# Gated delta rule: full-size products placed between the 32-block joins, and the turned blocks copied by ScalarE

## What was changed

Three things move. The first join's 192 small matmuls (`T32` 0) now have one full-size matmul after each group of 12: the 16 of the four RL jobs that used to follow the join. The second join (`T32` 1) has 8 full-size matmuls in the same way, those of KQ for the last chunk; KQ for the chunk before it now runs ahead of the second join, where all KQ used to follow it. The copies of the turned blocks into `turned` (four, 32 partitions each) go from VectorE, ahead of the first join's copies out, to ScalarE, after the four exponentials of RL. The ring of banks for this stage has another order, so the second join takes two banks of the first join and two of RL.

```diff
--- before.py
+++ after.py
@@ -358,7 +358,7 @@
 
 
         banks = [stack.enter_context(nc.psum_tensor(f"bank{n}", [P, T], F32))[:] for n in range(8)]
-        RINGS = {"work": (2, 3, 4, 5, 6), "side": (7, 1), "att": (2, 3, 4, 5, 6, 1), "out": (7,), "late": (0, 7, 1), "gdn": (2, 3, 4, 5), "extra": (0, 7, 1, 6), "core": (2, 3, 4, 5, 6, 7, 1, 0)}
+        RINGS = {"work": (2, 3, 4, 5, 6), "side": (7, 1), "att": (2, 3, 4, 5, 6, 1), "out": (7,), "late": (0, 7, 1), "gdn": (2, 3, 4, 5), "extra": (0, 7, 1, 6), "core": (2, 3, 4, 5, 1, 6, 0, 7)}
         taken = {ring: 0 for ring in RINGS}
         used = [0] * 8
         turn_of = {}
@@ -629,12 +629,14 @@
             groups = [g for g in scan_groups(s) if d is None or g[0] == d]
             return [(kind, s) + g for kind in kinds for g in groups]
 
+        BESIDE_JOIN = [[("RL", c, 0, hq) for c in range(LAT_CHUNK, CHUNKS) for hq in range(2)],
+                       [("KQ", CHUNKS - 1, hq) for hq in range(2)]]
+
         def core_jobs():
 
-            jobs = [("T32", 0)]
-            jobs += [("RL", c, 0, hq) for c in range(LAT_CHUNK, CHUNKS) for hq in range(2)]
-            jobs += [("T32", 1)]
-            jobs += [("KQ", c, hq) for c in range(LAT_CHUNK, CHUNKS) for hq in range(2)]
+            jobs = [("T32", 0)] + BESIDE_JOIN[0]
+            jobs += [("KQ", LAT_CHUNK, hq) for hq in range(2)]
+            jobs += [("T32", 1)] + BESIDE_JOIN[1]
             jobs += [("Z64", c) for c in range(2)]
             jobs += [("RL", c, 1, hq) for c in range(LAT_CHUNK, CHUNKS) for hq in range(2)]
             jobs += [("T64", 0), ("Z64", 2), ("T64", 1), ("Z64", 3)]
@@ -698,10 +700,33 @@
                         if n == 2 * GH - 1:
                             finish(m, job)
 
+            whole_dst = {}
+
+            def whole_product(job, i):
+
+                c, hq = job[1], job[-1]
+                if i == 0:
+                    if job[0] == "KQ":
+                        pe.wait_ge(q_silu, GH)
+                    whole_dst[job] = take(job, "core")
+                dst = whole_dst[job][:, i * P:(i + 1) * P]
+                if job[0] == "RL":
+                    d = job[2]
+                    g = 2 * d + hq
+                    m = nc.tensor.matmul(dst, pick(g, d * GH + 4 * hq + i), cumT[32 * g:32 * g + 32, tokens(c)],
+                                         start=True, stop=True)
+                else:
+                    h = 4 * hq + i
+                    m = nc.tensor.matmul(dst, k_fm[:, h, tokens(c)], q_fm[:, h, lat_tokens(c)], start=True, stop=True)
+                if i == 3:
+                    finish(m, job)
+
             def join_32(half, ring):
 
                 jobs = [("T32", d, half, q) for d, q in FOUR]
                 dsts = [take(job, ring) for job in jobs]
+                beside = [(job, i) for job in BESIDE_JOIN[half] for i in range(4)]
+                every = 2 * GH // len(beside)
                 for n in range(2 * GH):
                     u = 2 * GH * half + n
                     cols = slice(n * BLOCK, (n + 1) * BLOCK)
@@ -716,6 +741,8 @@
                                              start=True, stop=True)
                         if n == 2 * GH - 1:
                             finish(m, job)
+                    if n % every == every - 1:
+                        whole_product(*beside[n // every])
 
             def join_halves(half, ring="core"):
 
@@ -768,8 +795,6 @@
                 if n in (JOIN_AT, JOIN_AT + 1):
                     pe.wait_ge(inverse_in, 2)
                     off_diagonal(n - JOIN_AT)
-                if n == JOIN_AT + 2:
-                    join_halves(0, "extra")
 
             def level_64(kind, c):
                 dsts = [take((kind, d, c), "core") for d in range(2)]
@@ -789,8 +814,8 @@
 
             for job in core_jobs():
                 kind = job[0]
-                if kind == "T32" and job[1]:
-                    join_halves(job[1], "core")
+                if kind == "T32":
+                    join_halves(job[1], "core" if job[1] else "extra")
                 elif kind == "Z64":
                     pe.wait_ge(diagonal_ready, 4)
                     pe.wait_ge(cleared, 1)
@@ -802,23 +827,9 @@
                     for d in range(2):
                         wait_evacuated(pe, ("Z64", d, job[1]))
                     level_64("T64", job[1])
-                elif kind == "RL":
-                    c, d, hq = job[1:]
-                    dst = take(job, "core")
-                    g = 2 * d + hq
+                elif kind in ("RL", "KQ") and job not in BESIDE_JOIN[0] + BESIDE_JOIN[1]:
                     for i in range(4):
-                        m = nc.tensor.matmul(dst[:, i * P:(i + 1) * P], pick(g, d * GH + 4 * hq + i),
-                                             cumT[32 * g:32 * g + 32, tokens(c)], start=True, stop=True)
-                    finish(m, job)
-                elif kind == "KQ":
-                    c, hq = job[1:]
-                    pe.wait_ge(q_silu, GH)
-                    dst = take(job, "core")
-                    for i in range(4):
-                        h = 4 * hq + i
-                        m = nc.tensor.matmul(dst[:, i * P:(i + 1) * P], k_fm[:, h, tokens(c)], q_fm[:, h, lat_tokens(c)],
-                                             start=True, stop=True)
-                    finish(m, job)
+                        whole_product(job, i)
                 elif kind in ("KS", "VN", "S", "O"):
                     s, d, hq = job[1:]
                     c = scan_chunk(d, s)
@@ -884,6 +895,15 @@
                 last = nc.scalar.activation(gram[d][rows(b), :, rows(b)], inverses[d][rows(b), :, :], ACT.Copy)
             last.then_inc(diagonal_ready, 1)
 
+        def turned_on(act, d):
+
+            act.wait_ge(turned_in, d + 1)
+            for half in range(2):
+                part = rows(2 * d + half)
+                last = nc.scalar.activation(turned[part, :, rows(half)], turned_blocks[d][part, :, :], ACT.Copy)
+            if d:
+                last.then_inc(turned_ready, 1)
+
         def off_diagonals_out(act, half):
 
             for d, q in [(d, q) for q in range(2) for d in range(2)]:
@@ -1015,6 +1035,9 @@
                     wait_product(act, job)
                     ins = nc.scalar.activation(q_dec[d][hq][:, :, lat_tokens(c)], units(bank(job)), ACT.Exp)
                     release(ins, job)
+                    if job == BESIDE_JOIN[0][-1]:
+                        for side in range(2):
+                            turned_on(act, side)
                 elif kind == "VN":
                     s, d, hq = job[1:]
                     c = scan_chunk(d, s)
@@ -1121,15 +1144,6 @@
                 a, half = ((3, 0) if d else (0, 1))
                 nc.vector.memset(turned[rows(a), :, rows(half)], 0.0)
 
-            def turned_on(d):
-
-                dve.wait_ge(turned_in, d + 1)
-                for half in range(2):
-                    part = rows(2 * d + half)
-                    last = nc.vector.tensor_copy(turned[part, :, rows(half)], turned_blocks[d][part, :, :])
-                if d:
-                    last.then_inc(turned_ready, 1)
-
             def inverse_back():
 
                 dve.wait_ge(inverse_in, 2)
@@ -1225,8 +1239,6 @@
                     turn_scale(n - INVERSE_AT - 1)
                 if n in (INVERSE_AT + 2, INVERSE_AT + 3):
                     turn_out(n - INVERSE_AT - 2)
-                if n in (JOIN_AT + 1, JOIN_AT + 2):
-                    turned_on(n - JOIN_AT - 1)
             inverse_back()
 
             for job in core_jobs():
```

## What the kernel has to compute

```python
gcum = jnp.cumsum(gc, axis=-1)
decay = jnp.where(tril, jnp.exp(jnp.where(tril, diff, 0.0)), 0.0)
m = jnp.where(strict, jnp.einsum('nbhid,nbhjd->nbhij', kb, kc) * decay, 0.0)
tmat = lax.linalg.triangular_solve(eye + m, eye, left_side=True, lower=True, unit_diagonal=True)
u = jnp.einsum('nbhij,nbhjd->nbhid', tmat, vb)
w = jnp.einsum('nbhij,nbhjd->nbhid', tmat, kb * jnp.exp(gcum)[..., None])
def step(S, xs):
    attn = jnp.einsum('bhid,bhjd->bhij', q_i, k_i) * dec_i
    v_new = u_i - jnp.einsum('bhid,bhde->bhie', w_i, S)
    o = (jnp.einsum('bhid,bhde->bhie', q_i * jnp.exp(g_i)[..., None], S)
         + jnp.einsum('bhij,bhje->bhie', attn, v_new))
    S = S * jnp.exp(g_last)[..., None, None] + jnp.einsum('bhid,bhie->bhde', k_i * ..., v_new)
    return S, o
```

## Where the time went without the edit

| what | value |
|---|---|
| median of 3 runs | 1230.65 us (1228.9 to 1231.52) |
| profiled execution, its own time | 1229.24 us |
| its span in the trace | 1227.5 us |
| mean granted TensorE clock | 0.983 of full speed |
| busy share of TensorE, VectorE, ScalarE | 96%, 50%, 46% |
| chain of waits, TensorE's share of the span | 81% |

### Profiler output for the unedited kernel

The page is one execution under the profiler, slowest core; times in us unless marked ns, Lnnn a source line. Parts: engine busy times, 40 slices in busy tenths (PEclk is TensorE's granted clock), DMA queues, the critical chain, the costliest instruction groups (busy, mean ns, idle before and its releaser), DMA issues.

```text
span 1227.5 us, 18416 instructions
## 1 busy us (share of the span) xinstructions
PE 1173.6 (96%) x7329; PEld 934.3 (76%) x7329; DVE 619.8 (50%) x1013; ACT 568.2 (46%) x1089; POOL 121.2 (10%) x117
## 2 busy tenths in 40 slices
PE   6899989999999999999999889999989998999997
PEld 3577745469997777778888648788879976888886
DVE  2532258764742322332222276489986535666653
ACT  2622246774652223232222274856355535766642
POOL 0030320110010111011000000010015100111100
PEclk9899999999999999999999989999979998999999
DMA  9754656651334434334333452234203041766661
GB/s 342 225 163 143 186 171 239 210 138 33 106 101 123 137 121 130 118 108 116 95 95 98 147 140 77 69 78 114 68 20 87 2 120 53 211 184 188 187 189 69
DMA packets 222896, 159.56 MB, mean 130 GB/s; under 512 B 14795, under 2 KB 191325, under 8 KB 222813
## 3 DMA queue, kind: packets, MB, share of 16 engines
q1 hardware_dynamic: 222032, 158.11, 43.2%
q10 hardware_dynamic: 780, 0.29, 0.1%
HBM read 157.33 MB, written 1.05 MB: 129 GB/s over the span
## 4 chain that ended last, share of the span: by engine, by line
PE 81%; DVE 8%; ACT 6%; issue 2%; DMA 1%; SPq 1%; POOL 0%; DVEq 0%; ACTq 0%; POOLq 0%
PE bank L1458 42%; PE bank L1469 6%; PE bank L1690 5%; PE bank L1470 3%; PE bank L1445 2%; PE bank L1619 2%; PE bank L1762 2%; PE bank L1516 1%; PE bank L1547 1%; PE bank L1772 1%; DVE blocks L1095 1%; PE bank L1566 1%; DVE outer L1093 1%; PE bank L853 1%; DMA w_raw<-in_ada_w 1%
## 5 line engine op out<-in xcount | busy, mean ns | idle before, releaser
L1458 PE MATMUL bank<-h_both,w_hi 128*128 128x512 f32 (+1 forms) x1184 | 358.2, 385 | 0.1
L2181 DVE TENSOR_TENSOR w_lo<-w_raw,w_hi 128x1024 fp32r<-128x1024 f32 (+1 forms) x152 | 190.4, 1253 | 222.5 <-ACT w_hi L1849 221.5
L1458 PE MATMUL bank<-h_both,w_lo 128*128 128x512 f32 (+1 forms) x688 | 254.5, 370 | 0.0
L1458 PEld LDWEIGHTS bank<-h_both,w_hi 128*128 128x128 f32 x1184 | 217.6, 188 | 48.1 <-issue 6.1
L1849 ACT ACTIVATE w_hi<-w_raw 128x1024 fp32r<-128x1024 f32 (+1 forms) x152 | 157.8, 1038 | 76.4 <-PE bank L1458 52.8
L1458 PEld LDWEIGHTS bank<-h_both,w_lo 128*128 128x128 f32 x688 | 129.7, 188 | 22.4
L1470 PE MATMUL bank<-h_both,w_lo 128*128 128x256 f32 x308 | 86.5, 281 | 0.0
L1469 PE MATMUL bank<-h_both,w_hi 128*128 128x512 f32 x231 | 83.0, 398 | 1.4 <-DVE h_both L2238 1.0
L1458 PE MATMUL bank<-act_hi,w_hi 128*128 128x512 f32 x176 | 68.5, 389 | 0.0
L1458 PE MATMUL bank<-act_lo,w_hi 128*128 128x512 f32 x176 | 68.5, 389 | 0.0
L1458 PE MATMUL bank<-act_hi,w_lo 128*128 128x512 f32 x176 | 68.5, 389 | 0.0
(11 more groups left out here) (326 smaller groups left out, 2004.4 us busy)
## 6 DMA issues: line engine op xcount, KB each, us to landing
w_raw<-in_ada_w SPq DMA_DIRECT2D x96, 512.0 KB, 5.3
w_raw<-in_ffn_w_gate_up SPq DMA_DIRECT2D x88, 512.0 KB, 3.8
w_raw<-in_ffn_w_down SPq DMA_DIRECT2D x38, 512.0 KB, 3.9
w_raw<-in_gdn_w_in SPq DMA_DIRECT2D x32, 512.0 KB, 4.0
w_raw<-in_attn_w_in SPq DMA_DIRECT2D x14, 512.0 KB, 4.0
w_raw<-in_gdn_w_out SPq DMA_DIRECT2D x8, 512.0 KB, 5.4
w_raw<-in_ffn_w_down SPq DMA_DIRECT2D x8, 384.0 KB, 3.3
w_raw<-in_attn_w_in SPq DMA_DIRECT2D x8, 256.0 KB, 3.6
```

The lines of the kernel that those rows point to most:

```text
L1458: m = nc.tensor.matmul(dst, stationary(a, k), moving(b, k), start=(first and k == kk[0] and a == b == 0), stop=(last and k == kk[-1] and a ...
L2181: nc.vector.tensor_tensor(w_lo[where[key] % N_RAW][:, 0:tiles, 0:w], raw_slot(key)[:, 0:tiles, 0:w], w_hi[hi_slot(m)][:, 0:tiles, 0:w].bit ...
```

## Forecast, written ahead of the run

TensorE, short of work from 904.0 to 927.1 us, was the bound: joins, copies, Z64, last RL and bank waits summed to 923.7 us, 3.4 us gained. It took 3.1 us: 1227.5 us, range 1224.3 to 1230.2.

## Measured

The kernel now needs 0.82% more time.

The changed kernel takes 1239.84 us (1239.31 to 1240.95), the kernel before 1229.97 us beside it: ratio 1.0082, 95% interval 1.0066 to 1.0098, slower by 9.9 us. Its profiled execution took 1239.51 us, the span is 1237.8 us.

The account below looks back on a forecast made before the run.

Parts of the forecast that it names:

- the size of the interleaved join: First join with RL inside: its own 2.1 us plus 2.74 us of RL at full clock, ending near 908.8 us.
- If the clock holds: Condition on the whole sum; if the clock falls while TensorE waits for first-join copies, 1 to 2 us of gain remain.
- What the second join handed on: After the second join ends at 916.5 us: Z64 and last RL 4.8 us, bank waits 2.4 us, to 923.7.
- the 2.77 us of turned copies: VectorE, rid of 2.77 us ahead of the first join's copies, ends those copies at 912.9 us instead of 914.3.
- the forecast 3.1 us: Gain taken for the whole kernel, from 3.4 us summed up to the last RL product and passed to the end.
- The gap of 2.00 us in the first join: TensorE gap that no engine explains, before the clock falls to 0.50; if it stays, 1 to 2 us of gain remain.
- The 4.05 us of the chain for RL: First four RL jobs at the 0.50 clock level, said to take 4.05 us against 2.74 us at full clock.
- KQ's 5.57 us: All KQ, said to run at clock 0.50; a quarter of 5.57 us was taken for half of KQ at twice the clock.
- The rival named for the slower side: KQ ahead of the second join waits for VectorE's banks, gap stays, clock falls longer: about 1233.5 us; slower had chance 0.07.

## Looking back

### Why the prediction was wrong

**The main cause.** The kernel lost 9.9 us because single full-size products stand between the 32x32 products of the joins. Each such turn of TensorE costs about 0.28 us at full clock; at half clock a group of 6 small products and one full-size one took 0.99 us instead of 0.62. With the products put behind the joins and all else of the change kept, the kernel took 1230.29 us, ratio 1.0005 to the kernel before (0.9996 to 1.0015); with the kernel before and only the products placed between, 1242.81 us, ratio 1.011. With the same products in lumps of four it took 1229.96 us, ratio 1.0002, so it is the number of turns and not the stay inside the joins that costs. An estimate: 24 turns at 0.28 us are 6.7 us, and the rest of the 9.9 is in line with the longer time at half clock (below). The Trainium skill's page "TensorEngine Tiling (Array Packing)", section "Key Properties", says that a change of the tiling mode drains the engine. The traces agree in so far as a group of 6 small products and one full-size one took 0.62 us, against 1.63 / 4 = 0.41 us for the same products in lumps of four, with a quarter of the turns; that a drain is what fills the difference, no run here separates.

**The step that failed: the size of the interleaved join.** The prediction added the first join's own 2.1 us and 2.74 us of RL at the full-clock rate, to end near 908.8 us. That rate is of RL products back to back, which overlap one another. Between small products each cost 0.41 us and the groups 0.62 us at full clock and 0.99 us at half: the join took 13.0 us (904.71 to 917.7), not 4.8. The second join was sized in the same way, at 3.6 us with half of KQ; it took 5.6 us, from 922.28 to 927.88. The half of KQ that went ahead of it stood at nothing in the sum, as if hidden under VectorE's copies; it took 3.75 us at half clock and held up the second join until 922.28 us, 1.2 us after those copies had ended (921.13).

**"If the clock holds."** It did not, in any of the kernels. Full-size products between the small ones kept TensorE busy for 5.00 of 5 us from 905 to 910 us, and the granted clock still fell to 0.50 near 909.7 us, against 906.9 before and 908.5 with the products behind the joins. With only the first join interleaved, the profiled execution had the fall near 907.4 us under the same instructions, so the time of the fall differs between executions of the same code. A busy TensorE in the profile was no assurance of 2.4 GHz here. Over the stretch from the first join to the scan the mean granted clock was 0.72 after (36.9 us) and 0.74 before (26.6 us): about 20.7 us at 1.2 GHz instead of 13.8. A rough estimate from these (waits do not shrink with the clock): at full clock throughout the stretch would take 26.6 us after and 19.7 before, so some 6.9 of its 10.3 us more would be there at any clock, and some 3.4 are the longer time at half clock.

**What the second join handed on.** The prediction allowed 7.2 us from the end of the second join to the last RL product, of which 2.4 us were waits for banks; it took 8.75 us (927.88 to 936.63), and the clock fell again: it was 0.50 from 935 to 940 us, where the products behind RL ran. From the start of VectorE's copies at 927.86 us the scan's first product took 13.7 us, where it took 8.2 us from the end of KQ before. Before, KQ's 5.6 us behind the second join gave VectorE time for its copies; after, half of KQ stood inside that join. Turning the second join alone back (KQ's last half behind it, the first join still interleaved) gave 1233.26 us, ratio 1.0037: some 6 of the 9.9 us hang on the second join, though it has 8 of the 24 turns. The place of KQ alone is not what makes them: with the kernel before and only the interleaving added, KQ for the last chunk stood behind the second join for 4.14 us, and the loss was 13.4 us. How the 6 us divide between the turns, the missing cover and the second fall of the clock was not taken apart.

**VectorE's copies.** That the 2.77 us of turned copies stood ahead of the first join's copies out was right, but ridding VectorE of them bought nothing here: it then stood idle for 9.02 us, waiting for the join. On ScalarE they took 4.26 us and ended at 922.6 us, 14 us before T64 first needs them, so they did no harm either. This is read from the trace; no run has that part alone.

**The gain that was forecast.** With the products behind the joins, the rest of the change could still have brought part of the forecast 3.1 us, and it brought none (ratio 1.0005). The gap of 2.00 us in the first join stayed, RL ran at half clock for 5.06 us as before, KQ took 3.71 + 2.14 = 5.85 us with a gap of 1.06 us in it, against 5.57 before. Two rows were also misread. The 4.05 us of the chain for RL hold 27 of its 32 records, since the chain passes to VectorE at 912.16 us; the last RL product ended near 913.2. And KQ's 5.57 us were not all at half clock: their mean granted clock was 0.66. Half of KQ takes 3.71 us at half clock, so the 1.4 us that the sum gave it at full clock were too few; 1.9 would follow from that.

**The rival named for the slower side** (KQ waits for banks, the gap stays, the clock falls for longer, 1233.5 us) had the sign but mostly not the cause. The clock was low for longer, as it said. But the gap went away, KQ ahead of the second join waited 0.84 us for a bank, and it stands there in the kernel with the products behind the joins too, at no loss.

### What to carry to other kernels

Put work of one tile shape in one run on TensorE, and fill gaps with lumps of another shape, not with single products: four at a time cost nothing measurable here, one at a time cost 0.28 us per turn at full clock and delayed what waited for the joins. A rate that was read from a stream of like matmuls did not hold outside it here; before mixing kinds, look for a place in the trace where they already alternate and take the spacing of starts there. A filler that is moved to an earlier gap leaves its old place open, so see first what it covered.

### What was not expected of the hardware

- One full-size fp32 product took 0.41 us of the chain between 32x32 products, and four in a row 1.08 us, so each further one in the row 0.22 us. RL products (32 rows) and KQ products (128 rows) behaved alike: 0.41 and 0.42 us alone at full clock, 0.72 and 0.72 us at half.
- The granted clock fell while the profile showed TensorE busy without a break, in the stretch of alternating products (5.00 of 5 us busy from 905 to 910 us, the fall near 909.7).
- The gap of 2.00 us in the first join, which no engine explains, goes away when full-size products stand among the small ones, singly or in lumps of four, and stays when they stand behind. Lumps of four so won about 1.5 us in the first join with RL (904.29 to 911.86, 7.6 us, against 9.1 with the products behind), and gave it back later, where a gap of 0.63 us stood in its second join and the clock fell a second time (0.66 from 925 to 930 us).
- What the gaps are was not tried, but the traces hold a lead. In each of five such gaps (2.00 us before, 2.00 and 1.06 us with the products behind the joins, 0.63 us with lumps of four, 1.39 us with only the first join interleaved) one packet of 16 KB of the DMA queue that the profile calls "instruction" started 2.2 to 2.5 us before TensorE went on. So TensorE may have waited for its own instructions there; no run shows it.
